# A two-layer decoder trunk on one core: half an expert buffer loaded at the last branch sum, the last norm's rows made by TensorE, two queues at the top

### Which function is being tuned?

```python
def layer_norm(x, g, b):
    mu = jnp.mean(x, axis=-1, keepdims=True)
    var = jnp.mean(jnp.square(x - mu), axis=-1, keepdims=True)
    return (x - mu) * lax.rsqrt(var + EPS) * g + b

for l in range(DEPTH):                      # DEPTH = 2
    h = x @ w_in[l]                         # 1024 -> 7000 columns
    ...                                     # three causal mixers: o_mla, o_gdn, o_fox
    merged = sum over n of gates[n] * (branch[n] @ w_branch[l, n])
    x = layer_norm(DN_ALPHA * x + merged @ w_out[l], ln1_g[l], ln1_b[l])
    y = 0
    for e in range(16):                     # the router gives two experts to each token
        y = y + comb[:, e:e+1] * ((silu(x @ w_gate[l, e]) * (x @ w_up[l, e])) @ w_down[l, e])
    x = layer_norm(DN_ALPHA * x + y, ln2_g[l], ln2_b[l])
```

### What was edited?

It does four things.

- The load of expert part 8 into `mqk` is split: its second half is issued ahead of the loads of parts 0, 1 and 6, its first half stays behind the last output product.
- The rows g and b of the norm after the experts are no longer loaded by DMA. TensorE makes them in banks 2, 3, 0 and 1 with sixteen float32 products, each of one column of parameters (repeated) with the identity, behind the last scatter of the experts; VectorE reads them from the banks. In layer 1 four 512-column products, whose results were not used, are left out ahead of the turning of x.
- The second block of rows of x is loaded by ScalarE's queue, the first still by SyncE's, and the columns of norm parameters come in one load where there were two.
- The turn of the banks in the token mixing is moved on by four.

```diff
-for _i, (_name, _b) in enumerate([(_n, _i % NBANK) for _i, _n in enumerate(BANK_ORDER)] + FIXED):
+for _i, (_name, _b) in enumerate([(_n, (_i + 4) % NBANK) for _i, _n in enumerate(BANK_ORDER)] + FIXED):
...
+        def ln_bank(a, half):
+
+            return bank[(2, 3, 0, 1)[2 * a + half]]
...
             sp.dma_start(cst[:, C_ID:C_ID + P], consts[:, C_ID:C_ID + P]).then_inc(ident_loaded, 16)
-            for t in range(TT):
-                sp.dma_start(x_tok[:, t, :], x[t * P:(t + 1) * P, :]).then_inc((x_loaded, x1_loaded)[t], 16)
+            sp.dma_start(x_tok[:, 0, :], x[0:P, :]).then_inc(x_loaded, 16)
...
                 sp.wait_ge(gdn_mem_free, l + 1)
                 sp.sem_inc(wait_seen, 1)
-                for u in (2, 0, 1, 6):
+                for half in range(2):
+                    load_expert(2, half)
+                load_expert(8, 1)
+                for u in (0, 1, 6):
                     for half in range(2):
                         load_expert(u, half)
                 arrived(sp, "wo1_1")
                 sp.sem_inc(wait_seen, 1)
-                for half in range(2):
-                    load_expert(8, half)
+                load_expert(8, 0)
...
+                def ln_rows(l):
+
+                    for a in range(2):
+                        for k in range(DK):
+                            col = ln_col(l, 2 + a, k).broadcast_to([P, P])
+                            mm = pe.matmul(ln_bank(a, k // 4)[:, k % 4 * P:k % 4 * P + P], col, ident, start=k % 4 == 0, stop=True,
+                                           skip_group_check=True)
+                        mm.then_inc(ev["lnp_loaded"], 1)
+
...
                 def turn_x():
 
-                    if l:
-                        keep_clock(3, 4, 512)
                     for i in range(4):
...
                                     .then_inc(filled[DENSE[f"D{t}_{i}"][0]], 1)
 
+                ln_rows(l)
+
...
+            act.dma_start(x_tok[:, 1, :], x[P:T, :]).then_inc(x1_loaded, 16)
             act.dma_start(kr[64:96, 0, :].bitcast(I32), positions.partition_broadcast(32)).then_inc(first_loaded, 16)
...
-                        act.wait_ge(w_free[7], l * USES[7] + USES[7])
-                        act.dma_start(lnp_out[:, :, :], ln_params[2 * l + 1:2 * l + 2, :, :].rearrange("l a d -> (l a) d")
-                                      .partition_broadcast(P)).then_inc(ev["lnp_loaded"], 16)
...
-                dve.wait_ge(ev["lnp_loaded"], since("lnp_loaded") + 32)
+                dve.wait_ge(ev["lnp_loaded"], since("lnp_loaded") + 17)
                 for t in range(TT):
                     for half in range(2):
                         c = slice(512 * half, 512 * half + 512)
-                        ins = dve.scalar_tensor_tensor(x_tok[:, t, c], res[:, t, c], lnst[:, 4 * t:4 * t + 1], lnp_out[:, 0, c],
+                        ins = dve.scalar_tensor_tensor(x_tok[:, t, c], res[:, t, c], lnst[:, 4 * t:4 * t + 1], ln_bank(0, half)[:, :],
                                                        ALU.subtract, ALU.mult)
                     link(ins)
+                    dve.wait_ge(ev["lnp_loaded"], since("lnp_loaded") + 18)
                     dve.wait_ge(ev["ln_rstd"], since("ln_rstd") + (TT + t + 1))
                     for half in range(2):
                         c = slice(512 * half, 512 * half + 512)
-                        dve.scalar_tensor_tensor(x_tok[:, t, c], x_tok[:, t, c], rstd(t), lnp_out[:, 1, c],
+                        dve.scalar_tensor_tensor(x_tok[:, t, c], x_tok[:, t, c], rstd(t), ln_bank(1, half)[:, :],
                                                  ALU.mult, ALU.add).then_inc(ev["x_out"], 1)
```

More of the change, by code:

```diff
@@ L244 @@
               merged_ready=4, ln_var=4, ln_rstd=4, route_mask=2, xt_hi_made=3, xt_lo_made=3, rw_scaled=1, rwc_ready=1, score_exp=2, g_first=2, g_made=8, slot_ready=8,
-              oe_hi_made=16, lnp_loaded=32, x_mixed=4, x_out=4)
+              oe_hi_made=16, lnp_loaded=18, x_mixed=4, x_out=4)
 def build(nc, x, positions, w_in, w_uq, w_ukv, w_branch, w_out, w_gate, w_up, w_down, router_w,
@@ L292, in build @@
         pcols_all = sb("pcols_all", [P, L * PR])
-        ln_cols = sb("ln_cols", [P, 2 * L * DK])
+        ln_cols = sb("ln_cols", [P, 4 * L * DK])
         rowb = sb("rowb", [P, L * 16 + E])
@@ L366, in build @@
         res = fq[:, :, :].rearrange("p (t a) c -> p t (a c)", t=TT)
-        lnp, lnp_out = [x[:, :, :].rearrange("p (t a) c -> p t (a c)", t=TT) for x in (fk, mk)]
+        lnp = fk[:, :, :].rearrange("p (t a) c -> p t (a c)", t=TT)
         xgT = [o_mla, mv[:, :, :].rearrange("p t (a c) -> p (t a) c", c=T)]
@@ L492, in ln_col @@
         def ln_col(l, a, k):
-            c = (2 * l + a) * DK + k
+            c = (4 * l + a) * DK + k
             return ln_cols[:, c:c + 1]
+        def ln_bank(a, half):
+            return bank[(2, 3, 0, 1)[2 * a + half]]
         def gate_tile(c):
@@ L516, in build @@
         block = ctx.enter_context(nc.Block())
-        N_ROWS, N_FIRST, N_CONST = 2 + L, 2, 2
+        N_ROWS, N_FIRST, N_CONST = 3, 2, 2
         @block.sync
@@ L685, in turn_x @@
                     if l:
-                        keep_clock(7, 3, P)
+                        keep_clock(0, 3, P)
                 turn_x()
                 if l == 0:
-                    keep_clock(7, 4, P)
+                    keep_clock(0, 4, P)
                 pe.wait_ge(ev["xh_ready"], since("xh_ready") + 4)
@@ L758, in _ @@
                     pe.transpose(bank[7][:, 0:L * PR], prow[0:L * PR, :], cst[0:L * PR, 0:L * PR])
-                    pe.transpose(bank[7][:, P:P + 2 * L * DK], lnrow[0:2 * L * DK, :], cst[0:2 * L * DK, 0:2 * L * DK])\
+                    pe.transpose(bank[7][:, P:P + 4 * L * DK], lnrow[0:4 * L * DK, :], cst[0:4 * L * DK, 0:4 * L * DK])\
                         .then_inc(rows_turned, 1)
@@ L1301, in _ @@
             act.dma_start(prow[0:L * PR, :], param_rows).then_inc(rows_loaded, 16)
-            for l in range(L):
-                act.dma_start(lnrow[2 * DK * l:2 * DK * l + 2 * DK, :],
-                              ln_params[2 * l:2 * l + 1, :, :].rearrange("l a (k p) -> (l a k) p", p=P)).then_inc(rows_loaded, 16)
+            act.dma_start(lnrow[0:4 * L * DK, :], ln_params.rearrange("l a (k p) -> (l a k) p", p=P)).then_inc(rows_loaded, 16)
             act.dma_start(rowb[:, :], row_params.partition_broadcast(P)).then_inc(rows_loaded, 16)
@@ L1728, in param_columns @@
                 dve.tensor_copy(pcols_all[:, :], bank[7][:, 0:L * PR])
-                dve.tensor_copy(ln_cols[:, :], bank[7][:, P:P + 2 * L * DK]).then_inc(pcols_ready, 1)
+                dve.tensor_copy(ln_cols[:, :], bank[7][:, P:P + 4 * L * DK]).then_inc(pcols_ready, 1)
             for l in range(L):
@@ L2022, in _ @@
                     ins = dve.tensor_tensor(rw2[:, :, a * E:(a + 1) * E], rw[:, :, :],
-                                            ln_cols[:, (2 * l + a) * DK:(2 * l + a + 1) * DK].unsqueeze(2).broadcast_to([P, DK, E]), ALU.mult)
+                                            ln_cols[:, (4 * l + a) * DK:(4 * l + a + 1) * DK].unsqueeze(2).broadcast_to([P, DK, E]), ALU.mult)
                 ins.then_inc(ev["rw_scaled"], 1)
```

### Where does the old version spend its time?

How to read it: one execution, slowest core, us unless ns; L and a number is a source line. 1 busy time by engine, 2 the same in 40 slices (tenths; PEclk the granted TensorE clock), 3 DMA queues, 4 the chain that set the end, 5 groups by cost and what they waited for, 6 DMA issues and landing times.

```text
span 1096.3 us, 18458 instructions
## 1 busy us (share of the span) xinstructions
PE 1068.7 (97%) x7780; PEld 750.1 (68%) x7780; DVE 502.5 (46%) x1017; ACT 403.6 (37%) x751; POOL 10.9 (1%) x16
## 2 busy tenths in 40 slices
PE   7999999999999999999899999999999999999996
PEld 7998899989754434343399979998996534343432
DVE  5775775468563111110268667655684711111103
ACT  5467564547222111111254656545471211111112
POOL 0001000000000000000000010000000000000000
PEclk9999999999999999999999999999999999999998
DMA  8650622327849999999935324422297599999994
GB/s 296 229 184 20 231 79 87 139 84 293 348 157 411 425 427 426 427 426 425 412 109 220 115 84 171 152 78 78 78 359 294 236 408 427 426 426 427 426 427 171
DMA packets 70377, 291.57 MB, mean 266 GB/s; under 512 B 5357, under 2 KB 9749, under 8 KB 45205
## 3 DMA queue, kind: packets, MB, share of 16 engines
q1 hardware_dynamic: 69200, 286.01, 65.4%
q10 hardware_dynamic: 1093, 4.34, 1.0%
HBM read 289.29 MB, written 1.05 MB: 265 GB/s over the span
## 4 chain that ended last, share of the span: by engine, by line
PE 83%; DMA 5%; DVE 5%; SPq 4%; ACT 2%; issue 1%; ACTq 0%; DVEq 0%
PE bank L1177 15%; PE bank L702 10%; PE bank L711 10%; PE bank L715 10%; PE bank L1220 8%; PE bank L1035 5%; DMA fqk<-in_w_down 5%; SPq L571 4%; PE bank L856 3%; PE bank L647 3%; PE bank L1085 2%; PE bank L641 2%; PE bank L884 1%; PE bank L883 1%; PE bank L1141 1%
## 5 line engine op out<-in xcount | busy, mean ns | idle before, releaser
L715 PE MATMUL bank<-xh,W_lo 128*128 128x256 f32 x1000 | 143.4, 282 | 0.0
L715 PEld LDWEIGHTS bank<-xh,W_lo 128*128 128x128 f32 x1000 | 129.7, 190 | 0.1
L2221 DVE SCALAR_TENSOR_TENSOR zs<-bank,slot_w,zs 128x512 f32<-128x512 f32 x16 | 12.0, 751 | 192.0 <-PE bank L1177 192.0
L1761 DVE TENSOR_TENSOR W_lo<-W,hi_front 128x1024 fp32r<-128x1024 f32 x62 | 74.2, 1223 | 43.8 <-ACT hi_front L1340 43.3
L1761 DVE TENSOR_TENSOR W_lo<-W,w_hi 128x1024 fp32r<-128x1024 f32 (+1 forms) x96 | 90.1, 953 | 8.4 <-ACT w_hi L1340 7.7
L702 PE MATMUL bank<-xh,w_hi 128*128 128x256 f32 x568 | 87.5, 290 | 0.0
L1340 ACT ACTIVATE w_hi<-W 128x1024 fp32r<-128x1024 f32 (+1 forms) x96 | 79.5, 838 | 17.5 <-PE bank L711 16.2
L711 PE MATMUL bank<-xl,w_hi 128*128 128x256 f32 x568 | 82.9, 282 | 1.1 <-DVE xl L2034 1.1
L2231 DVE TENSOR_TENSOR oe_lo<-bank,oe_hi 128x512 fp32r<-128x512 f32 x32 | 22.1, 692 | 134.0 <-ACT oe_hi L1658 134.0
L702 PEld LDWEIGHTS bank<-xh,w_hi 128*128 128x128 f32 x568 | 74.3, 189 | 1.2 <-issue 0.3
L711 PEld LDWEIGHTS bank<-xl,w_hi 128*128 128x128 f32 x568 | 73.6, 188 | 1.9 <-DVE xl L2034 1.9
(11 more groups left out here) (343 smaller groups left out, 1881.6 us busy)
## 6 DMA issues: line engine op xcount, KB each, us to landing
W<-in_w_in SPq DMA_DIRECT2D x22, 2048.0 KB, 8.4
gdn_body<-in_w_up SPq DMA_DIRECT2D x24, 1024.0 KB, 18.4
W<-in_w_gate SPq DMA_DIRECT2D x24, 1024.0 KB, 19.0
W<-in_w_down SPq DMA_DIRECT2D x24, 1024.0 KB, 22.2
gdn_body<-in_w_gate SPq DMA_DIRECT2D x20, 1024.0 KB, 22.6
gdn_body<-in_w_down SPq DMA_DIRECT2D x16, 1024.0 KB, 20.7
W<-in_w_branch SPq DMA_DIRECT2D x6, 2048.0 KB, 8.5
W<-in_w_up SPq DMA_DIRECT2D x12, 1024.0 KB, 18.3
```

The costliest lines, as they stand in the source:

```text
L715: mm = pe.matmul(o, lo[:, k, :], a_hi[:, k, :], start=False, stop=k == w_rows(j) - 1)
L1761: dve.tensor_tensor(lo_half(i), piece_of_w(i), hi_half(i).bitcast(F32), ALU.subtract).then_inc(ev["lo_made"], 1)
```

### How fast was the old version?

| | |
|---|---|
| measured, median of 3 | 1101.32 us (1099.93 to 1102.14) |
| profiled execution, time | 1098.06 us |
| its span | 1096.3 us |
| TensorE busy | 1068.7 us (97%) |
| VectorE, ScalarE busy | 502.5 us (46%), 403.6 us (37%) |
| mean granted TensorE clock | 0.996 of full |
| weights' DMA queue | 286.01 MB, 65.4% of 16 engines' span |
| VectorE, one 128x512 scalar_tensor_tensor with a PSUM operand (line 2221) | 751 ns |
| start of the first transposes, of the first product | 5.29 us, 10.66 us |
| chain that ended last | PE 83%, DMA 5%, DVE 5%, SyncE's queue 4% |

### Faster or slower?

Change in run time: +0.36%.

| | before | after |
|---|---|---|
| time, median of 6 | 1101.13 us (1099.9 to 1102.76) | 1104.9 us (1104.18 to 1106.14) |
| profiled execution, time | 1098.06 us | 1106.14 us |
| its span | 1096.3 us | 1104.4 us |
| TensorE busy | 1068.7 us | 1078.1 us |
| HBM read | 289.29 MB | 287.21 MB |

The medians lie 3.8 us apart; the ratio is 1.0036, with a 95% interval from 1.0025 to 1.0047. The two profiled executions differ by 8.1 us, because the one of before was shorter than every other recorded run of its kernel and the one of after the longest of its own. So the traces are compared here stage by stage, not by their spans.

A forecast was written before the change was run, and what follows sets the result against it. The prediction took the DMA engines, full at 427 GB/s, to bound the kernel through the experts. Its terms, 1.6 + 1.6 + 0 = 3.2 us more, gave 1104.4 us, between 1101.2 and 1106.2 us.

The forecast's parts named there:

- the rows of the norm: Closing each layer: sixteen TensorE products, 4.0 us, now on the path where loads were long there; 1.6 us more per layer.
- the top: At the kernel's start: first product hangs on ScalarE's halves of weights, moves at most half a microsecond either way; counted 0.
- The moved half: In the experts: worth 2 x 2.45 us if the queue stayed full behind it; it doesn't, so counted as nothing.
- the one that the forecast named: Ahead of SyncE's issue at 350.93 us: engines run dry some 2.5 us sooner and wait for the same issue.
- The turn between the layers: Norm after layer 0's experts: products begin at 544.55 us, g ready at about 546.7, b at about 548.7; 1.6 us more.
- VectorE's reading of a bank: Norm, behind the wait for b: four to six operations at 751 ns instead of 710, 0.2 to 0.3 us per layer.
- The wait for b: Norm of layer 0: b ready at about 548.7 us, where VectorE before took it at 547.5; put at 1.3 us later.
- The end of the last layer: Norm of layer 1: b ready near 1091.0 us against 1089.66, 1.4 us later, plus bank reads; 1.6 us more.
- The turned banks: Banks moved on in the token mixing: counted as nothing.
- The strongest rival: Experts: stretch ahead of the 350.93 us issue also shortens, 4.9 us back against 3.2 us of norm; faster by over 0.2%: 0.11.

The follow-up runs named there:

- the top alone: The kernel before with only the second block of x moved ahead in ScalarE's queue: 1102.09 us against 1100.16, ratio 1.0016 (1.0007 to 1.0026).

### Why was the prediction right in its main cause, and where it missed?

The forecast was 1104.4 us, 3.2 us more, and the change measured 1104.9 us, 3.8 us more (ratio 1.0036, 1.0025 to 1.0047). The main cause of the measured outcome is the one it named: the rows of the norm, made by TensorE on the path that closes each layer. With that part alone, turned banks included, the kernel took 1103.91 us against 1100.16 for the unchanged one beside it, ratio 1.0036 (1.0025 to 1.0048). But the forecast priced the time of the products themselves, while most of their cost comes from their place behind a branch, with a pause that it didn't foresee; and it put at nothing a cost of 1.9 us at the top. That the total came so close is in part luck.

- **The moved half was counted as nothing. Right.** The DMA engines run full through the experts, so 1 MB taken out of that stretch looks like 2.45 us in each layer. But early in the stretch the queue already ran low, waiting for a load that follows TensorE's first pair. In the changed kernel the engines moved 8 and 0 GB/s for two microseconds ahead of that load's bytes, where before they had moved 270 and 205. With the half alone moved the kernel took 1100.15 us against 1100.16, and the experts of layer 0 took 182.82 us, as before. The time was lost in several gaps, though, not all in the one that the forecast named.
- **The turn between the layers was put at 1.6 us; it cost 1.0 us.** The sixteen products took 3.84 us, foreseen as 4.0. The mis-sized terms are two. For VectorE's reading of a bank 0.2 to 0.3 us was added; it cost nothing, as these operations took 743 and 745 ns each with an operand in a bank and 746 and 749 ns without. The 710 ns of the forecast is half of what a row of two operations shows, and no time of a single one. The wait for b was put at 1.3 us (its own times, 548.7 and 547.5 us, give 1.2) and measured as 1.0: VectorE's second step began 3.93 us after TensorE's first instruction behind the last scatter, against 2.93 us before.
- **The end of the last layer was put at 1.6 us; it cost 2.3 us, and not in the way foreseen.** TensorE paused for 1.47 us after its thirteenth instruction of 32, with no wait in the program; without the pause the end would have cost some 0.8 us. With the same products ahead of the branch for overflowing experts instead of behind it (x and the half as before), the pause was gone and the kernel took 1101.54 us against 1103.91, 2.4 us less; turn and end were then 0.2 and 0.1 us above before. So of the 3.4 us that the rows cost in that pair of traces, 3.1 us come from their place behind the branch: TensorE's wait at the branch stands ahead of them in each layer, and in the last one the pause. Why TensorE pauses isn't shown. A late fetch of instructions behind the jump is one reading; another is that the products, when moved, lie elsewhere in the code, and no run shifted them without the branch. The Trainium skill, "Runtime: NRT & Kernel Launch", section "Instruction fetch mechanics", says that a taken branch whose target isn't in the two pages at hand forces a DMA fetch before execution goes on, in pages of 16 KiB. The trace of the changed kernel agrees with that rule only in part: one packet of 0.02 MB moved on the queue for instructions about 1 us ahead of the pause. But layer 0 has the same jump and such a packet at about 551.8 us and no pause within its 32 instructions, and with the products ahead of the branch a packet at about 1090.4 us came with no pause either. Why only the last layer pauses stays open.
- **The top was counted as nothing, give or take half a microsecond. Wrong: it cost 2.0 us in the trace.** The step looked only at ScalarE's halves of weights. What moved were two DMAs ahead of them. The first transposes went from 5.29 to 6.49 us, since the second block of x was issued 0.45 us ahead of the first; VectorE's first operation went from 5.37 to 7.83 us, since the positions and constants stood behind 512 KB in one queue. With the top alone the kernel took 1102.09 us against 1100.16, ratio 1.0016 (1.0007 to 1.0026). With the second block behind those small loads the transposes began at 5.55 us and VectorE at 5.61 us, and the one execution took 1100.8 us against 1100.39. The Trainium skill, "DMA: Bandwidth & Descriptors", section "Issuing engines are not separate DMA queues", says that loads started by different engines run on the same 16 DMA engines and interleave, and that a second issuer saves only the time to issue; the trace agrees, as the block needed first landed later, not sooner, once a second queue took the other: TensorE had it at 6.49 us, or at 5.55 us with the other block issued behind it, against 5.29 us with one queue.
- **The turned banks were counted as nothing.** Nothing speaks against it: the kernel with the rows ahead of the branch has them too, its token mixing took the same 180.4 to 180.5 us, and the stages that the rows touch were 0.3 us above before.
- **The total came close partly because misses offset each other.** For the rows, 0.6 us too much at the turn stands against 0.7 us too little at the end. With the top the stages of the traces add up to 2.0 + 1.0 + 2.3 = 5.3 us, above the measured 3.8 and just past its interval's upper end, 5.2; the rows and the top, each measured alone, add up to 3.75 + 1.93 = 5.7 us. What takes the rest back is open. The base moves: the unchanged kernel took 1101.13 us beside the changed one and 1100.16 us beside the variants. And the stage of the output product and the router took 62.5 to 64.7 us in the traces, with the granted clock at half for more or less of it: an unchanged kernel profiled again was 2.2 us longer than its first trace in these stages. The changed kernel's mean granted clock was 0.994 in its traced execution and 0.996 or 0.997 in its other five, while the unchanged kernel had 0.992 to 0.994 in 22 of 28; but with the rows alone it was 0.995 to 0.997 as well, and that kernel's median shows the full 3.75 us. So shorter dips aren't shown to be the offset.
- **The strongest rival, 1099.6 us with both halves gained in full,** failed on the gap that stayed tied to TensorE.

### What carries over to other kernels?

Work that closes a layer is worth trying ahead of a branch instead of behind it: in the traces the same sixteen products cost 0.3 us ahead of one and 3.4 us behind it, by the medians 1.4 and 3.8 us. It has to be safe there: in this kernel the branch, if taken, would overwrite the rows, so they could stand ahead of it only because these inputs don't take it. Before a transfer is moved out of a full stretch, look for the place where the queue already runs dry, since what is saved in front only widens that gap. Splitting the first loads over two queues gained nothing in either order tried: it cost 1.9 us with the large block ahead, and 0.4 us in one execution with the block needed first issued first and nothing small and urgent behind a large one. And single profiles of two kernels can differ by more than the effect, so compare them stage by stage.

### What did the runs show of the hardware beyond that?

- TensorE paused for 1.47 and 1.59 us, in two kernels and in the last layer alone, after the thirteenth of 32 instructions that wait for nothing.
- In some executions the granted clock falls to half in the router's stage, in others of the same kernel it doesn't. In the changed kernel's trace TensorE had been busy for 2.31 of 3.00 us as it fell, and the stage took 64.74 us instead of 62.48:

```profile
325.00:328.00 3.00, 2.31 (x13) 2.11 (x12) 2.64 (x8) 1.19 (x4) 0.00 (x0) 0.72 0.65 216
328.00:330.00 2.00, 2.00 (x12) 2.00 (x11) 1.79 (x9) 1.18 (x2) 0.00 (x0) 0.50 1.00 414
330.00:332.00 2.00, 2.00 (x7) 1.48 (x7) 1.69 (x11) 0.00 (x0) 0.00 (x0) 0.50 1.03 434
```

- VectorE's 128x512 scalar_tensor_tensor with one operand in a bank was no slower than from memory: 743 and 745 ns on average in the two steps of the norm, against 746 and 749 ns.
